# Two layers and a second block on one core: the low part of X moved to VectorE, and the experts' own rows worked out before the shared ones

## The chip, the cores and the metric

The kernel runs on one core of a Trainium2 chip. The metric is the time of one execution in microseconds (us); lower is better. Engines: TensorE (PE) multiplies matrices, VectorE (DVE) and ScalarE (ACT) work elementwise, GpSimd (POOL) does the same more slowly and also issues DMAs, SyncE (SP) issues most of the DMAs. Engines wait for each other by semaphores only.

## The reference

Everything is float32. A sequence of 256 tokens of width 1024 goes through two layers of a first block, each attention, layer norm, a mixture of experts and layer norm again, and then through a second block of two layers (MLPs, an mLSTM, a Mamba mixer). The change is in the mixture of experts alone, which runs once in each of the two first layers:

```
g_logits = x @ w_group + b_group                 # 4 groups; the best one is taken
e_logits = x @ w_expert + b_expert               # 16 experts; the two best in that group
gate = softmax(top_logit) * g_w
order tokens by expert, pad each expert's tokens to whole blocks, gather their rows of x
ys = (silu(xs @ w1[e]) * (xs @ w3[e])) @ w2[e]   # 16 experts, 1024 -> 512 -> 1024
out[token] = sum of its two rows, weighted by gate
```

## The kernel before

Tokens lie on the 128 partitions in two tiles (`NT` = 2). A product that must be exact is made from two halves: a high part, rounded to the fast 32-bit format of TensorE, and a low part, which is the rest; `L509`, `L510` and `L511` are the three matmuls of such a product.

After the layer norm, X is transposed on TensorE and split into `XTh` (ScalarE, L709) and `XTl` (VectorE, L721). The router's product (24 matmuls, L509 to L511) gives the 20 logits in transposed form. VectorE copies them out (`rowT`, L2109), TensorE turns them back (L2059), and VectorE picks the group and the two experts of each token with a long row of very small operations (L2111 to L2138). `choose` (L2099 to L2105) is called three times there: it marks the first best entry of a row. TensorE then counts, with matrices of ones, which place each token has in its expert (L2064 to L2068).

From the places VectorE computes slot rows. Each of the 16 experts owns a block of 64 rows; what is beyond 64 goes into 7 shared blocks (`N_OVER`), at a row that needs a running sum over the experts (L2167, L2168). Slots 0 to 511 are group 0 and 512 to 1023 group 1 (own blocks); the 448 slots of the shared blocks are group 2. The groups are gathered in the order 0, 2, 1.

The gather is a matmul with a 0/1 matrix `pick`: `choose_slots` compares a ramp of slot numbers with each token's rows (L1416, L1419) and signals `pick_ready`. For each group and each of 8 column blocks j of X, TensorE runs 4 matmuls, two tiles by `Xh` and `Xl` (L1247), into one of two PSUM banks, j even and j odd. ScalarE moves the even bank out (L1360), VectorE the odd one (L1427, `move`). From j = 2 on TensorE waits until the bank has been moved, so j = 3 waits for VectorE's first `move`.

`Xh` and `Xl` are the two parts of X for this gather, with the columns in another order, so that each is read with a step of 8 elements. Before, ScalarE writes `Xh` in one instruction (L2074) and GpSimd writes `Xl` in two (L1201).

The order of the work is written out by hand for each engine; there is no scheduler. VectorE's order before is: transposes of X, logits, choice, all slot rows, `choose_slots(0)`, `choose_slots(1)`, `over_vector` (which weights the shared blocks need, L2205 to L2219), `move(0)`, `choose_slots(2)`, `move(1)`, `move(2)`. The weights of the experts (L1262, L1285 and the shared ones L1298, L1320) are loaded by SyncE; three pieces before the gather, the fourth when all of the gather has been moved out, and the others as buffers come free.

Of the kernel before, what the change touches and what calls it, by code (L numbers as in the profile page):

```python
# [152 lines left out]
def build(nc, A, out):  # L153
    S, D = A["x"].shape[1:]
    L = A["w_in"].shape[0]
    NT = S // P
    KD = D // P
# [14 lines left out]
    with ctx:  # L172
# [22 lines left out]
        X = sb("X", [P, NT, D])  # L195
# [59 lines left out]
        rank = sb("rank", [P, 16])  # L255
# [936 lines left out]
        def over_pool(pool, l):  # L1192

            up = [A[n].rearrange("l e (r j) n -> (l e r) (j n)", j=4) for n in ("w1", "w3")]
            down = A["w2"].rearrange("l e (r q) n -> (l e r) (q n)", q=2)

            root_pool(pool, 4)
            root_pool(pool, NT)
            pool.wait_ge(xh_ready, l + 1)
            for tt in range(NT):  # L1200
                last = nc.gpsimd.tensor_tensor(Xl[:, tt, :, :], X[:, tt, :].rearrange("p (f j) -> p j f", j=KD),  # L1201
                                               Xh[:, tt, :, :].bitcast(F32), ALU.subtract)
            last.then_inc(xl_ready, 1)
            pool.wait_ge(over_rows, l + 1)
            if l + 1 < L:
                nc.gpsimd.tensor_copy(wr_h[:, 0, :, :], wr_h[:, l + 1, :, :].bitcast(F32))
                nc.gpsimd.tensor_copy(wr_l[:, 0, :, :], wr_l[:, l + 1, :, :].bitcast(F32)).then_inc(params_ready, 1)
            for o in range(N_OVER):
                for c in range(6):
                    n = (l * N_OVER + o) * 6 + c  # L1210
                    if o == 0 and c == 2:
                        pool.wait_ge(gather_act, 12 * (l + 1))
                        pool.wait_ge(gather_dve, 12 * (l + 1))
                    if n >= 3:
                        pool.wait_ge(over_used, n - 2)
# [14 lines left out]
            root_pool(pool, NT)  # L1230

        def expert_tensor(pe, t):
            for g, of in enumerate(GROUPS):
                n = 64 * N_OVER if of == 2 else 512
                pe.wait_ge(pick_ready, t.group.at(1))
                if g == 0:
                    pe.wait_ge(xh_ready, t.block.at(N_BLOCKS, per=N_BLOCKS))
                    pe.wait_ge(xl_ready, t.block.at(N_BLOCKS, per=N_BLOCKS))
                for j in range(KD):
                    if g > 0 or j >= 2:  # L1240
                        if j % 2 == 0:
                            pe.wait_ge(gather_act, t.gathered.at(j // 2))
                        else:
                            pe.wait_ge(gather_dve, t.gathered.at(j // 2))
                    for tt in range(NT):
                        for x in (Xh, Xl):
                            last = nc.tensor.matmul(ps[:, 2 + j % 2, 0:n], x[:, tt, j, :], pick[:, g % 2, tt, 0:n],  # L1247
                                                    start=(tt == 0 and x is Xh), stop=(tt == NT - 1 and x is Xl))
                    last.then_inc(gather_to_act if j % 2 == 0 else gather_to_dve, 1)
                t.add(group=1, gathered=4)  # L1250
# [154 lines left out]
                    over_store(f // 2)  # L1405
            t.add(block=N_BLOCKS, even=8, odd=8, fixed=E, chunk=6 * N_OVER, over=N_OVER)

        def expert_vector(dve, t, l, first, second):
            TT, TS, STT = nc.vector.tensor_tensor, nc.vector.tensor_scalar, nc.vector.scalar_tensor_tensor
            dve.wait_ge(slots_ready, t.block.at(N_BLOCKS, 16, N_BLOCKS))  # L1410
            slot = kv_all[:, 0:512]
# [15 lines left out]
                    nc.vector.tensor_copy(XG[GROUPS[g]][:, 2 * i + 1, 0:n], ps[:, 3, 0:n]).then_inc(gather_dve, 1)  # L1427

            choose_slots(0)
            choose_slots(1)  # L1430
            over_vector(dve, t, l)
            move(0)
# [638 lines left out]

        def route_scalar(act, t):
            turn_scalar(act, t, x_groups(X)[1])
            nc.scalar.copy(Xh[:, :, :, :], X[:, :, :].rearrange("p t (f j) -> p t j f", j=KD)).then_inc(xh_ready, 1)  # L2074
            g = small[:, 1, 0:8]
            act.wait_ge(dve_did, t.dve_step.at(2))
            nc.scalar.activation(g, g, ACT.Exp).then_inc(act_did, 1)
            d = small[:, 2, 0:2]
            act.wait_ge(dve_did, t.dve_step.at(4))
            nc.scalar.activation(d, d, ACT.Exp).then_inc(act_did, 1)  # L2080
            t.add(pe_step=3, act_step=2, dve_step=4)

        def route_vector(dve, t, l):
# [7 lines left out]
            score, one, other = view(7, 16), view(8, 16), view(9, 16)  # L2091
            gsum = view(10, 1)
            wide_ = lambda a, n: a.to_broadcast([P, NT, n])
            ranks = lambda n: rank[:, 0:n].unsqueeze(1).to_broadcast([P, NT, n])
            TT, TS = nc.vector.tensor_tensor, nc.vector.tensor_scalar

            def choose(dst, values, best, n):

                TT(dst, values, wide_(best, n), ALU.is_ge)  # L2099
                dve.drain()  # L2100
                TT(dst, dst, ranks(n), ALU.mult)
                dve.drain()
                nc.vector.tensor_reduce(top, dst, AX, ALU.max)
                dve.drain()
                TT(dst, dst, wide_(top, n), ALU.is_equal)  # L2105
                dve.drain()

            dve.wait_ge(pe_did, t.pe_step.at(1))
            nc.vector.tensor_copy(rowT[0:20, 1, :], ps[0:20, 0, 0:S]).then_inc(dve_did, 1)  # L2109
            dve.wait_ge(pe_did, t.pe_step.at(2))  # L2110
            TT(lg, ps[:, 1, 0:40].rearrange("p (t n) -> p t n", t=NT),  # L2111
               b_router[:, l, :].unsqueeze(1).to_broadcast([P, NT, 20]), ALU.add)
# [38 lines left out]
            dve.wait_ge(pe_did, t.pe_step.at(3))  # L2151
            place, count = ps[:, 2, 0:32].rearrange("p (t e) -> p t e", t=NT), ps[:, 2, 32:48]
            beyond, at_row, work = (by_tile_of(route[:, 32 * i:32 * (i + 1)]) for i in (1, 2, 3))
            n_over, sum_a, sum_b, before, first_row = (route[:, 128 + 16 * i:144 + 16 * i] for i in range(5))
            ranked = rank[:, 0:16]
            TS(beyond, place, 64.0, None, ALU.is_gt)
            TS(n_over, count, 64.0, None, ALU.is_gt)
            TS(first_row, ranked, -64.0, 1023.0, ALU.mult, ALU.add)
            dve.drain()
            nc.vector.scalar_tensor_tensor(n_over, count, 128.0, n_over, ALU.is_gt, ALU.add)  # L2160
            dve.drain()
            nc.vector.scalar_tensor_tensor(n_over, count, 192.0, n_over, ALU.is_gt, ALU.add)
            TT(at_row, place, first_row.unsqueeze(1).to_broadcast([P, NT, 16]), ALU.add)
            dve.drain()
            src, dst = n_over, sum_a
            for k in (1, 2, 4, 8):
                nc.vector.tensor_copy(dst[:, 0:k], src[:, 0:k])  # L2167
# [14 lines left out]
            TT(work, one, at_row, ALU.mult)  # L2182
            TT(beyond, other, at_row, ALU.mult)
            dve.drain()
            row_of = route[:, 208:212]
            nc.vector.tensor_reduce(row_of[:, 0:NT].unsqueeze(2), work, AX, ALU.add)
            nc.vector.tensor_reduce(row_of[:, NT:2 * NT].unsqueeze(2), beyond, AX, ALU.add)
            dve.drain()
            nc.vector.tensor_copy(y_row[:, :, :].rearrange("p k t -> p (k t)"), row_of)
            for g in (1, 2):  # L2190
                TS(route[:, 208 + 4 * g:212 + 4 * g], row_of, 512.0 * g, None, ALU.subtract)
            t.add(pe_step=3, act_step=2, dve_step=4)
            return first, second

        def over_vector(dve, t, l):
            TT, TS = nc.vector.tensor_tensor, nc.vector.tensor_scalar
# [26 lines left out]
        def by_tile_of(a):  # L2223
            return a.rearrange("p (t e) -> p t e", t=NT)
# [29 lines left out]
        def first_layer_vector(dve, t, l):  # L2254
            attention_prepare_vector(dve, t, l)
            softmax_heads_vector(dve, t, l)
            attention_finish_vector(dve, t, l)
            layer_norm_vector(dve, t)
            first, second = route_vector(dve, t, l)
            expert_vector(dve, t, l, first, second)  # L2260
            layer_norm_vector(dve, t)


# [1382 lines left out]
```

## Time and profile before

| | us |
|---|---|
| median of 3 timed runs | 2580.89 (2580.89 to 2583.08) |
| the profiled execution | 2582.16 |
| its span, first to last instruction | 2580.3 |
| PE busy | 2236.1 (87%) |
| DVE busy | 1153.5 (45%) |
| ACT busy | 819.7 (32%) |
| POOL busy | 222.0 (9%) |

The span holds the whole program. The stage that the change touches, from the transposes of X to the end of the gather, lies at about 342 to 400 us in the first layer and at about 998 to 1055 us in the second. Busy shares are means over stages with different limits; here only the waits inside this stage matter.

### The profile page before, as it was taken

How to read it: one execution, taken by the hardware profiler on the slowest of the kernel's cores; microseconds unless marked ns; L12 is line 12 of the kernel's file. 1: busy time of each engine (PE TensorE's matmuls, PEld its weight loads, DVE VectorE, ACT ScalarE, POOL GpSimd, SP SyncE). 2: the span in 40 equal slices, each digit the busy share in tenths (PEclk: the TensorE clock that was granted, in tenths of full speed). 3: DMA queues.
4: the chain of work that ended last, by engine and by line, in shares of the span. 5: the costliest groups of instructions: out<-in, count | busy, mean ns of one | idle time of the engine just before them, and what ended most of it. 6: DMA issues, size and time to landing. Idle time of an engine off the chain costs nothing.

```text
span 2580.3 us, 29453 instructions
## 1 busy us (share of the span) xinstructions
PE 2236.1 (87%) x10942; PEld 1534.3 (59%) x10942; DVE 1153.5 (45%) x1577; ACT 819.7 (32%) x1069; POOL 222.0 (9%) x259
## 2 busy tenths in 40 slices
PE   5897659999498866899949997979989989898998
PEld 4773244443277424444317886768867868676787
DVE  2733351000374345200025555475565566767555
ACT  2333211000143231100013434443333344494443
POOL 4000011111000000132210001010010010001000
PEclk9989679999798867999979998889989999998999
DMA  9429628999442882799965554345545535324553
GB/s 175 142 94 359 213 102 326 417 413 397 135 152 86 310 294 102 295 415 413 415 235 180 185 173 154 116 139 179 180 156 178 190 131 178 131 83 138 163 193 116
DMA packets 213823, 545.14 MB, mean 211 GB/s; under 512 B 25084, under 2 KB 40540, under 8 KB 188224
## 3 DMA queue, kind: packets, MB, share of 16 engines
q1 hardware_dynamic: 187456, 507.74, 54.7%
q0 software_dynamic: 18320, 22.55, 3.6%
q10 hardware_dynamic: 7920, 13.18, 1.4%
q8 instruction: 76, 1.25, 0.2%
q14 instruction: 51, 0.42, 0.0%
HBM read 611.92 MB, written 13.25 MB: 242 GB/s over the span
## 4 chain that ended last, share of the span: by engine, by line
issue 42%; PE 18%; DMA 4%; DVE 2%; POOL 2%; POOLq 1%; ACT 1%; DVEq 0%; ACTq 0%; SPq 0%
PE ps L1262 4%; DMA ring<-in_ada_w 3%; PE ps L1285 2%; PE ps L509 2%; PE ps L510 2%; PE ps L511 2%; PE ps L1298 2%; POOL rs L2281 1%; PE ps L977 1%; PE ps L1320 1%; DMA proj<-in_w 1%; POOLq L2280 1%; PE ps L1247 1%; DVE w_lo L487 0%; ACT w_hi L480 0%
## 5 line engine op out<-in xcount | busy, mean ns | idle before, releaser
L487 DVE TENSOR_TENSOR w_lo<-ring,w_hi 128x2048 fp32r<-128x2048 f32 (+4 forms) x232 | 502.5, 2168 | 503.4 <-ACT w_hi L480 498.7
L480 ACT CAST w_hi<-ring 128x2048 fp32r<-128x2048 f32 (+4 forms) x232 | 418.9, 1807 | 721.4 <-PE ps L511 656.5
L509 PE MATMUL ps<-w_hi,XTh 128*128 128x512 f32 (+4 forms) x1328 | 522.4, 393 | 27.0 <-DVE w_lo L487 14.8
L510 PE MATMUL ps<-w_lo,XTh 128*128 128x512 f32 (+4 forms) x1328 | 514.1, 387 | 0.0
L511 PE MATMUL ps<-w_hi,XTl 128*128 128x512 f32 (+4 forms) x1328 | 513.2, 386 | 0.0
L509 PEld LDWEIGHTS ps<-w_hi,XTh 128*128 128x128 f32 x1328 | 257.7, 194 | 86.2 <-issue 15.0
L511 PEld LDWEIGHTS ps<-w_hi,XTl 128*128 128x128 f32 x1328 | 256.6, 193 | 52.0
L510 PEld LDWEIGHTS ps<-w_lo,XTh 128*128 128x128 f32 x1328 | 257.8, 194 | 48.1
L977 PE MATMUL ps<-ring,mid 128*32 128x512 f32 x576 | 106.0, 756 | 55.1 <-DMA ring<-in_ada_w 39.7
L509 PE MATMUL ps<-w_hi,hTh 128*128 128x512 f32 x320 | 125.0, 391 | 0.0
L511 PE MATMUL ps<-w_hi,hTl 128*128 128x512 f32 x320 | 124.7, 390 | 0.0
L510 PE MATMUL ps<-w_lo,hTh 128*128 128x512 f32 x320 | 124.7, 390 | 0.0
L1441 DVE TENSOR_TENSOR feat<-feat,ps 128x256 f32<-128x256 f32 x32 | 13.5, 421 | 223.3 <-ACT feat L1367 223.3
L1262 PE MATMUL ps<-moe_w,proj 128*64 128x512 f32 x416 | 93.8, 594 | 4.6 <-DMA moe_w<-in_w 2.6
L2322 PE MATMUL ps<-ident,Y 128*128 128x128 f32 x96 | 23.4, 426 | 83.6 <-DVE Y L2357 83.6
L1447 DVE COPY feat<-ps 128x256 f32<-128x256 f32 x32 | 13.6, 425 | 170.5 <-PE ps L1269 170.5
L2279 POOL TENSOR_SCALAR rs<-small 128x1 f32<-128x1 f32 x24 | 16.5, 689 | 830.5 <-ACTq L2274 829.8
L1262 PE MATMUL ps<-moe_w,feat 128*64 128x512 f32 x384 | 87.6, 600 | 0.0
L933 DVE SCALAR_TENSOR_TENSOR Y<-ps,Y 128x512 f32<-128x512 f32 x96 | 65.7, 688 | 33.7 <-PE ps L511 33.3
L1285 PE MATMUL ps<-moe_w,feat 128*64 128x512 f32 x352 | 79.6, 594 | 0.0
L977 PEld LDWEIGHTS ps<-ring,mid 128*32 128x32 f32 x576 | 15.2, 120 | 108.2 <-DMA ring<-in_ada_w 73.3
L698 PE MATMUL ps<-ident,X 128*128 128x128 f32 x64 | 15.7, 427 | 66.6 <-DVEq L819 39.6
(521 smaller groups left out, 2991.2 us busy)
## 6 DMA issues: line engine op xcount, KB each, us to landing
moe_w<-in_w SPq DMA_DIRECT2D x144, 1024.0 KB, 9.8
ring<-in_ffn_w SPq DMA_DIRECT2D x128, 1024.0 KB, 5.1
ring<-in_ada_w SPq DMA_DIRECT2D x72, 1024.0 KB, 7.0
proj<-in_w SPq DMA_DIRECT2D x48, 1024.0 KB, 9.9
ring<-in_w_in SPq DMA_DIRECT2D x24, 1024.0 KB, 5.8
ring<-in_mb_w_in SPq DMA_DIRECT2D x20, 1024.0 KB, 5.1
ring<-in_ml_w_in SPq DMA_DIRECT2D x12, 1024.0 KB, 5.2
ring<-in_w_out SPq DMA_DIRECT2D x8, 1024.0 KB, 6.7
```

Source lines behind the costliest of these rows:

```text
L480: nc.scalar.copy(w_hi[:, i, 0:n], ring[:, j, 0:n]).then_inc(hi_ready, 1)
L487: nc.vector.tensor_tensor(w_lo[:, i, 0:n], ring[:, j, 0:n], w_hi[:, i, 0:n].bitcast(F32), ALU.subtract).then_inc(raw_used, 1)
L509: nc.tensor.matmul(out, sh, mh, start=start, stop=False)
L510: nc.tensor.matmul(out, sh, ml, start=False, stop=False)
L511: return nc.tensor.matmul(out, sl, mh, start=False, stop=stop)
L933: nc.vector.scalar_tensor_tensor(yy, ps[:, 6 + tt, :], weight(tt), yy, ALU.mult, ALU.add).then_inc(y_used, 1)
L977: done_ = nc.tensor.matmul(ps[32 * j:32 * j + 32, 7, :], c_wide[:, feature, at_column:at_column + 32], piece[:, q, :], start=start, stop=stop)
L1247: last = nc.tensor.matmul(ps[:, 2 + j % 2, 0:n], x[:, tt, j, :], pick[:, g % 2, tt, 0:n], start=(tt == 0 and x is Xh), stop=(tt == NT - 1 ...
L1262: last = nc.tensor.matmul(ps[64 * hf:64 * hf + 64, f % 2, :], columns[:, j, :], w[:, :, c:c + 256], start=(j == 0), stop=(j == KD - 1))
L1285: last = nc.tensor.matmul(ps[64 * nh:64 * nh + 64, 6 + f % 2, :], hT[:, q, hf * 64:(hf + 1) * 64], fixed_w[u % 4][:, hf, c:c + 512], start ...
L1298: last = nc.tensor.matmul(ps[64 * hf:64 * hf + 64, 2 + m, 0:256], columns[:, j, :], over_w[n % 3][:, at_:at_ + 256], start=(j == 0), stop= ...
L1320: last = nc.tensor.matmul(ps[64 * nh:64 * nh + 64, 5, :], hT[:, q, hf * 64:(hf + 1) * 64], over_w[n % 3][:, c:c + 512], start=(hf == 0 and ...
```

## The change

GpSimd no longer computes the low part `Xl`. ScalarE writes `Xh` in two instructions, one for each tile of tokens, and signals each. VectorE computes the two halves of `Xl`, one before it waits for the router's product and one right behind the copy `rowT`. `choose` compares and multiplies in one instruction for each tile where it used two instructions over both tiles. The slot rows are computed in two parts: first those that hold if a token lies in its expert's own block (a row beyond gets 4096 added, which no ramp matches), then `choose_slots(0)`, and only then, in `shared_rows_vector`, the running sum and the rows with the shared blocks, ahead of `choose_slots(1)`.

```diff
-            pool.wait_ge(xh_ready, l + 1)
-            for tt in range(NT):
-                last = nc.gpsimd.tensor_tensor(Xl[:, tt, :, :], X[:, tt, :].rearrange("p (f j) -> p j f", j=KD),
-                                               Xh[:, tt, :, :].bitcast(F32), ALU.subtract)
-            last.then_inc(xl_ready, 1)
...
             choose_slots(0)
+            shared_rows_vector(dve, one, other)
+            dve.drain()
             choose_slots(1)
             over_vector(dve, t, l)
             move(0)
...
-            nc.scalar.copy(Xh[:, :, :, :], X[:, :, :].rearrange("p t (f j) -> p t j f", j=KD)).then_inc(xh_ready, 1)
+            for tt in range(NT):
+                nc.scalar.copy(Xh[:, tt, :, :], X[:, tt, :].rearrange("p (f j) -> p j f", j=KD)).then_inc(xh_ready, 1)
...
-                TT(dst, values, wide_(best, n), ALU.is_ge)
-                dve.drain()
-                TT(dst, dst, ranks(n), ALU.mult)
+                for tt in range(NT):
+                    nc.vector.scalar_tensor_tensor(dst[:, tt, :], values[:, tt, :], best[:, tt, :], rank[:, 0:n],
+                                                   ALU.is_ge, ALU.mult)
                 dve.drain()
...
+            def low_part(tt):
+                dve.wait_ge(xh_ready, t.block.at(N_BLOCKS, 2, N_BLOCKS) - 1 + tt)
+                TT(Xl[:, tt, :, :], X[:, tt, :].rearrange("p (f j) -> p j f", j=KD),
+                   Xh[:, tt, :, :].bitcast(F32), ALU.subtract).then_inc(xl_ready, 1)
+
+            low_part(0)
             dve.wait_ge(pe_did, t.pe_step.at(1))
             nc.vector.tensor_copy(rowT[0:20, 1, :], ps[0:20, 0, 0:S]).then_inc(dve_did, 1)
+            low_part(1)
             dve.wait_ge(pe_did, t.pe_step.at(2))
...
+            TS(beyond, place, 64.0, None, ALU.is_gt)
+            TS(first_row, ranked, -64.0, 1023.0, ALU.mult, ALU.add)
+            TS(n_over, count, 64.0, None, ALU.is_gt)
+            dve.drain()
+            TT(at_row, place, first_row.unsqueeze(1).to_broadcast([P, NT, 16]), ALU.add)
+            nc.vector.scalar_tensor_tensor(n_over, count, 128.0, n_over, ALU.is_gt, ALU.add)
+            dve.drain()
+
+            nc.vector.scalar_tensor_tensor(work, beyond, 4096.0, at_row, ALU.mult, ALU.add)
+            nc.vector.scalar_tensor_tensor(n_over, count, 192.0, n_over, ALU.is_gt, ALU.add)
+            dve.drain()
+            own = [by_tile_of(small[:, 11, 32 * k:32 * k + 32]) for k in range(2)]
+            TT(own[0], one, work, ALU.mult)
+            TT(own[1], other, work, ALU.mult)
+            dve.drain()
+            for k in range(2):
+                nc.vector.tensor_reduce(route[:, 208 + 2 * k:210 + 2 * k].unsqueeze(2), own[k], AX, ALU.add)
+            dve.drain()
+            TS(route[:, 212:216], route[:, 208:212], 512.0, None, ALU.subtract)
...
+        def shared_rows_vector(dve, one, other):
...
             src, dst = n_over, sum_a
             for k in (1, 2, 4, 8):
...
-            row_of = route[:, 208:212]
+            row_of = route[:, 216:220]
...
             nc.vector.tensor_copy(y_row[:, :, :].rearrange("p k t -> p (k t)"), row_of)
-            for g in (1, 2):
-                TS(route[:, 208 + 4 * g:212 + 4 * g], row_of, 512.0 * g, None, ALU.subtract)
...
+            dve.drain()
+            TS(row_of, row_of, 1024.0, None, ALU.subtract)
```

The first place is on VectorE, behind the router's product; `rowT` is the copy of the logits, `small` and `rank` are the small operands of the choice. Before:

```order
L2109 COPY rowT<-ps 20x256
L2110 REGISTER_ALU
L2111 ISA
L2111 TENSOR_TENSOR small<-ps,b_router 128x40
L2114 TENSOR_REDUCE small<-small 128x2
L2099 TENSOR_TENSOR small<-small 128x8
L2101 TENSOR_TENSOR small<-small,rank 128x8
```

The same place in the changed kernel:

```order
L2107 TENSOR_TENSOR Xl<-X,Xh 128x1024
L2111 REGISTER_ALU
L2112 COPY rowT<-ps 20x256
L2106 REGISTER_ALU
L2107 TENSOR_TENSOR Xl<-X,Xh 128x1024
L2114 REGISTER_ALU
L2115 ISA
L2115 TENSOR_TENSOR small<-ps,b_router 128x40
L2118 TENSOR_REDUCE small<-small 128x2
L2097 SCALAR_TENSOR_TENSOR small<-small,rank 128x4 x2
```

One half of `Xl` now stands ahead of the copy and one between the copy and the first operation on the logits; compare and multiply have become one pair.

The second place is on VectorE too, from the last step of the rows to the first `move` (`COPY proj<-ps`, which TensorE's j = 3 waits for). Before:

```order
L2187 TENSOR_REDUCE route<-route 128x2
L2189 CAST y_row<-route 128x4
L2191 TENSOR_SCALAR route<-route 128x4 x2
L1410 ISA
L1416 TENSOR_SCALAR pick<-kv,route 128x512 x2
L1419 SCALAR_TENSOR_TENSOR pick<-kv,route,pick 128x512 x2
L1416 TENSOR_SCALAR pick<-kv,route 128x448 x2
L1419 SCALAR_TENSOR_TENSOR pick<-kv,route,pick 128x448 x2
L2205 TENSOR_TENSOR kv<-kv,route 128x112
...
L1427 COPY proj<-ps 128x512
```

In the changed kernel:

```order
L2178 TENSOR_SCALAR route<-route 128x4
L1405 ISA
L1411 TENSOR_SCALAR pick<-kv,route 128x512 x2
L1414 SCALAR_TENSOR_TENSOR pick<-kv,route,pick 128x512 x2
L2190 COPY route<-route 128x1
L2191 TENSOR_TENSOR route<-route 128x15
...
L2214 TENSOR_SCALAR route<-route 128x4
L1411 TENSOR_SCALAR pick<-kv,route 128x448 x2
L1414 SCALAR_TENSOR_TENSOR pick<-kv,route,pick 128x448 x2
L2226 TENSOR_TENSOR kv<-kv,route 128x112
...
L1422 COPY proj<-ps 128x512
```

The running sum and all that follows from it have moved from ahead of the first `pick` to between the first and the second. They still stand ahead of the first `move`.

## Rows read from the trace of the kernel before

**Rows 1.** Busy time by stretch: start and end, length, each engine, granted clock, DMA.

```profile
core 0: us, PE busy (x) PEld busy (x) DVE busy (x) ACT busy (x) POOL busy (x), PEclk, DMA share, GB/s
376.40:399.90 23.50, 21.31 (x89) 15.23 (x89) 10.71 (x17) 7.52 (x12) 2.74 (x4) 1.00 0.01 0
400.00:450.00 50.00, 49.06 (x270) 19.66 (x268) 3.78 (x9) 3.67 (x8) 8.06 (x8) 1.00 1.01 407
```

**Rows 2.** Timeline at the end of the router's product, first layer.

```profile
start us, us, engine line op out<-in xcount [idle before <-releaser]
347.53 3.93 ACT L2074 CAST Xh<-X 128x2048 fp32r<-128x2048 f32 x1
351.54 5.69 POOL L1201 TENSOR_TENSOR Xl<-X,Xh 128x1024 fp32r<-128x1024 f32 x2 [13.48 <-ACT Xh L2074]
353.27 0.41 DVE L2109 COPY rowT<-ps 20x256 f32<-20x256 f32 x1 [4.91 <-PE ps L511]
354.49 0.20 DVE L2111 TENSOR_TENSOR small<-ps,b_router 128x40 f32<-128x40 f32 x1 [0.81 <-PE ps L2059]
355.00 2.25 DVE L2099 TENSOR_TENSOR small<-small 128x8 f32<-128x8 f32 x1
357.80 0.17 DVE L2105 TENSOR_TENSOR small<-small 128x8 f32<-128x8 f32 x1
```

**Rows 3.** Timeline, the same in the second layer.

```profile
1006.73 5.69 POOL L1201 TENSOR_TENSOR Xl<-X,Xh 128x1024 fp32r<-128x1024 f32 x2 [13.47 <-ACT Xh L2074]
1010.27 2.18 DVE L2099 TENSOR_TENSOR small<-small 128x8 f32<-128x8 f32 x1
```

**Rows 4.** Timeline of VectorE in the choice of the first expert, first layer.

```profile
358.79 0.26 DVE L2125 TENSOR_TENSOR small<-small 128x16 f32<-128x16 f32 x2
359.13 0.19 DVE L2127 TENSOR_REDUCE small<-small 128x2 f32<-128x32 f32 x1
359.39 0.19 DVE L2099 TENSOR_TENSOR small<-small 128x32 f32<-128x32 f32 x1
359.92 0.19 DVE L2103 TENSOR_REDUCE small<-small 128x2 f32<-128x32 f32 x1
```

**Rows 5.** Timeline of VectorE in the slot rows, first layer.

```profile
364.98 0.19 DVE L2156 TENSOR_SCALAR route<-ps 128x32 f32<-128x32 f32 x1 [1.01 <-PE ps L2068]
...
365.41 0.17 DVE L2160 SCALAR_TENSOR_TENSOR route<-ps,route 128x16 f32<-128x16 f32 x1
365.66 0.18 DVE L2162 SCALAR_TENSOR_TENSOR route<-ps,route 128x16 f32<-128x16 f32 x1
...
366.00 0.15 DVE L2167 COPY route<-route 128x1 f32<-128x1 f32 x1
...
368.55 0.19 DVE L2182 TENSOR_TENSOR route<-small,route 128x32 f32<-128x32 f32 x1
...
369.27 0.17 DVE L2189 CAST y_row<-route 128x4 int32<-128x4 f32 x1
...
369.49 0.88 DVE L1416 TENSOR_SCALAR pick<-kv,route 128x512 fp32r<-128x512 f32 x2
```

**Rows 6.** Timeline from the first `pick` to TensorE's j = 3, first layer.

```profile
371.78 0.81 DVE L1416 TENSOR_SCALAR pick<-kv,route 128x448 fp32r<-128x448 f32 x2
...
371.92 0.79 PE L1247 MATMUL ps<-pick,Xh 128*128 128x512 f32 x1 [6.98 <-DVE pick L1419]
...
376.57 0.69 DVE L1427 COPY proj<-ps 128x512 f32<-128x512 f32 x1 [0.20 <-issue]
...
377.32 0.51 PE L1247 MATMUL ps<-pick,Xh 128*128 128x512 f32 x1 [0.31 <-DVE proj L1427]
```

**Rows 7.** Groups by shape: count, busy us, mean ns.

```profile
L480 ACT CAST w_hi<-ring 128x2048 fp32r<-128x2048 f32 x204 | 388.6, 1906 | 600.2 <-PE ps L511 535.4 <-DMA ring<-in_w_out 27.9 <-DMA ring<-in_w_in 27.8
L487 DVE TENSOR_TENSOR w_lo<-ring,w_hi 128x1024 fp32r<-128x1024 f32 x8 | 9.8, 1225 | 3.9 <-ACT w_hi L480 3.9
L1201 POOL TENSOR_TENSOR Xl<-X,Xh 128x1024 fp32r<-128x1024 f32 x4 | 11.4, 2864 | 26.9 <-ACT Xh L2074 26.9
```

**Rows 8.** Busy time by stretch around TensorE's pauses, columns as in rows 1.

```profile
119.58:122.39 2.81, 0.00 (x2) 0.00 (x1) 2.81 (x4) 2.38 (x2) 0.00 (x0) 1.00 0.00 0
354.35:362.60 8.25, 0.00 (x1) 0.00 (x0) 6.05 (x23) 0.21 (x1) 2.88 (x2) 0.59 0.00 1
111.39:117.02 5.63, 5.63 (x20) 5.27 (x20) 0.69 (x1) 0.59 (x1) 0.00 (x0) 0.50 0.34 122
298.25:301.30 3.05, 3.05 (x8) 0.55 (x8) 0.00 (x0) 0.00 (x0) 0.00 (x0) 0.50 0.76 292
371.90:376.40 4.50, 4.48 (x11) 3.52 (x12) 3.87 (x13) 0.58 (x1) 0.00 (x0) 0.50 0.00 0
```

**Rows 9.** Timeline of TensorE behind two pauses.

```profile
111.39 1.94 PE L621 MATMUL ps<-ident,proj 128*128 128x128 f32 x8 [3.39 <-DVE latent_l L723]
298.25 3.40 PE L977 MATMUL ps<-ring,mid 128*32 128x512 f32 x8 [2.78 <-DMA ring<-in_ada_w]
```

More of the change, by code:

```diff
@@ L1236, in expert_tensor @@
                 if g == 0:
-                    pe.wait_ge(xh_ready, t.block.at(N_BLOCKS, per=N_BLOCKS))
-                    pe.wait_ge(xl_ready, t.block.at(N_BLOCKS, per=N_BLOCKS))
+                    pe.wait_ge(xh_ready, t.block.at(N_BLOCKS, 2, N_BLOCKS))
+                    pe.wait_ge(xl_ready, t.block.at(N_BLOCKS, 2, N_BLOCKS))
                 for j in range(KD):
@@ L1406, in expert_scalar, with expert_vector @@
             t.add(block=N_BLOCKS, even=8, odd=8, fixed=E, chunk=6 * N_OVER, over=N_OVER)
-        def expert_vector(dve, t, l, first, second):
+        def expert_vector(dve, t, l, first, second, one, other):
             TT, TS, STT = nc.vector.tensor_tensor, nc.vector.tensor_scalar, nc.vector.scalar_tensor_tensor
@@ L2093, in route_vector @@
             wide_ = lambda a, n: a.to_broadcast([P, NT, n])
-            ranks = lambda n: rank[:, 0:n].unsqueeze(1).to_broadcast([P, NT, n])
             TT, TS = nc.vector.tensor_tensor, nc.vector.tensor_scalar
             def choose(dst, values, best, n):
-                TT(dst, values, wide_(best, n), ALU.is_ge)
-                dve.drain()
-                TT(dst, dst, ranks(n), ALU.mult)
+                for tt in range(NT):
+                    nc.vector.scalar_tensor_tensor(dst[:, tt, :], values[:, tt, :], best[:, tt, :], rank[:, 0:n],
+                                                   ALU.is_ge, ALU.mult)
                 dve.drain()
@@ L2153, in route_vector @@
             beyond, at_row, work = (by_tile_of(route[:, 32 * i:32 * (i + 1)]) for i in (1, 2, 3))
+            n_over, _, _, _, first_row = (route[:, 128 + 16 * i:144 + 16 * i] for i in range(5))
+            ranked = rank[:, 0:16]
+            TS(beyond, place, 64.0, None, ALU.is_gt)
[16 more added lines that the diff above has]
+            TS(route[:, 212:216], route[:, 208:212], 512.0, None, ALU.subtract)
+            t.add(pe_step=3, act_step=2, dve_step=4)
+            return first, second, one, other
+        def shared_rows_vector(dve, one, other):
+            TT, TS = nc.vector.tensor_tensor, nc.vector.tensor_scalar
+            beyond, at_row, work = (by_tile_of(route[:, 32 * i:32 * (i + 1)]) for i in (1, 2, 3))
             n_over, sum_a, sum_b, before, first_row = (route[:, 128 + 16 * i:144 + 16 * i] for i in range(5))
             ranked = rank[:, 0:16]
[L2156 to L2164, printed above, removed]
             src, dst = n_over, sum_a
@@ L2189, in route_vector @@
             nc.vector.tensor_copy(y_row[:, :, :].rearrange("p k t -> p (k t)"), row_of)
-            for g in (1, 2):
-                TS(route[:, 208 + 4 * g:212 + 4 * g], row_of, 512.0 * g, None, ALU.subtract)
-            t.add(pe_step=3, act_step=2, dve_step=4)
-            return first, second
+            dve.drain()
+            TS(row_of, row_of, 1024.0, None, ALU.subtract)
         def over_vector(dve, t, l):
@@ L2258, in first_layer_vector @@
             layer_norm_vector(dve, t)
-            first, second = route_vector(dve, t, l)
-            expert_vector(dve, t, l, first, second)
+            first, second, one, other = route_vector(dve, t, l)
+            expert_vector(dve, t, l, first, second, one, other)
             layer_norm_vector(dve, t)
```

## Prediction

> **What bounds the kernel now.** I read the busy shares first, then the busy time by stretch, then the timelines of the stage in question. TensorE is the engine that sets the end in the expert phase: in the 50 us behind the gather it is busy for 49.06 us at the full clock [rows 1]. That phase starts when the gather ends, and so do the loads that it still needs (the fourth weight piece waits for the last `move`). A microsecond gained or lost at the end of the gather is therefore a microsecond of the program, once in each of the two layers. Ahead of the gather TensorE mostly waits for VectorE: for 6.98 us before the first gather matmul, and for 0.31 us before j = 3, whose releaser is VectorE's first `move` [rows 6]. That small second wait matters most. It says that from there on the pace is set by the first `move`, not by the first `pick`: TensorE starts j = 0 at 371.92 and could have gone on with j = 3 0.31 us before it did. Behind that wait the gather runs without a long gap, 21.31 us busy of 23.50 [rows 1].
>
> So the sum is made for one instant, the start of VectorE's first `move` (376.57) and TensorE's j = 3 behind it (377.32), and then once more for the speed at which TensorE goes on from there.
>
> **The change, part by part, for one layer.**
>
> *GpSimd leaves the stage: about -2.05.* The first operation of `choose`, on 8 elements, takes 2.25 us; its twin of the same shape takes 0.17 [rows 2]. It ends at 355.00 + 2.25 = 357.25, and GpSimd's `Xl` ends at 351.54 + 5.69 = 357.23. In the second layer it takes 2.18 us and ends at 1012.45, GpSimd at 1012.42 [rows 3]. Two equal coincidences: an operation with both inputs in SBUF is held until GpSimd is through, while L2111, which has one input in PSUM, runs beside it in 0.20 us. Without GpSimd's work it costs 0.17, so the gain is 2.08 in one layer and 2.01 in the other. I see no reason for it to stay.
>
> *VectorE computes `Xl`: +1.0.* The first half waits for the first half of `Xh`. ScalarE starts at 347.53 and needs 3.93 us for both [rows 2], so half is there at about 349.5 and the second at 351.5. The first subtraction lies in VectorE's idle time before `rowT` (4.91 us until 353.27) and costs nothing for any price up to 3.7 us. The second starts behind the copy `rowT`, at about 353.60, and what queues behind it is L2111, which started at 354.49 and with it the whole choice. Its price isn't in the trace. From below there is a subtraction of the same size without a step, 1225 ns; from above GpSimd's own, 2864 ns [rows 7]. The read with a step of 8 elements is seen on ScalarE: 3.93 us for 2048 elements against 1906 ns without a step [rows 2, 7], a factor of 2.06. I take 2.0 us, ScalarE's time for half of the same data. So L2111 starts at about 353.60 + 2.0 - 0.1 = 355.5 (a small operation starts a little before the one ahead of it ends) in place of 354.49: +1.0. By the bounds it is +0.25 to +1.9.
>
> ScalarE's row shows that each element costs more when the next one is 32 bytes away. The Trainium skill, "SBUF — State Buffer", section "Door 1: The DMA port swizzle", says that SBUF is read at full rate only within lines of 16 bytes and that crossing into a new line costs extra; the Trainium skill, "VectorE: DVE Perf Modes", section "Mode 1× (REGULAR) — the baseline", says that odd strides merely put VectorE into its plain mode, in which a float32 operation with two inputs is anyway. By the second rule the subtraction would stay near 1.2 us and the term would be +0.25; by the first it is the +1.0 that I take. ScalarE's row agrees with the first, and no row of before shows VectorE.
>
> *`choose`: -0.3.* A step of one operation over 32 elements and the drain behind it takes 0.265 us (359.39 to 359.92 is two) [rows 4]. Two steps, 0.53, become one step of a pair. A pair without scalars from memory takes 0.34 (358.79 to 359.13). The new pair reads its scalar from a tile, which I put at up to 0.1 more. Three calls, each 0.09 to 0.19 less: -0.3 in all, bounds 0 and -0.6.
>
> *Own rows first: -2.60 for `pick`, +1.17 for the first `move`.* Before, 364.98 to 369.49 is 4.51 us from the counts to the first comparison [rows 5]. Now there are: three operations (0.43), three steps of two each (0.34, 0.34, and 0.36 for the two products), two reductions (0.36; products and reductions together are 368.55 to 369.27), one small operation (0.08). That is 1.91, so the first `pick` comes 2.60 earlier. What was taken out now follows `choose_slots(0)`: from the running sum to the end of the reductions 366.00 to 369.27, 3.27 us, and then the conversion and the last subtraction, each now with a drain behind it, 0.25 + 0.25 (the pitch of a single step, 365.41 to 365.66) [rows 5]. That is 3.77. All of it stands ahead of the first `move`, with `choose_slots(1)` and `over_vector` still between (371.78 to 376.57) [rows 6]. So the first `move` shifts by 3.77 - 2.60 = +1.17 relative to the counts. The products and the reductions are simply made twice. GpSimd's indirect loads of the first two shared pieces, which wait for `over_vector`, shift as little and aren't needed until well into the expert phase.
>
> *Sum at the first `move`:* -2.05 + 1.0 - 0.3 + 1.17 = -0.18 us, with ends -1.2 and +1.0.
>
> *TensorE's clock behind the new wait: +2.25.* TensorE now starts the gather 2.05 - 1.0 + 0.3 + 2.60 = 3.95 us earlier, at about 368.0. It can do j = 0 to 2, 12 matmuls; at the lower clock 11 of them fill the 4.50 us from 371.90 to 376.40 [rows 8], so it is through in about 5.1 us, at 373.1. Then it waits for the first `move` until about 377.1: 4.0 us idle where there were 0.31. Before, it had just reached the full clock at that point and kept it to the end of the gather [rows 1]. What a pause does is in rows 8 and 9: after 2.81 us idle the clock was still 1.00; in the 8.25 us idle from 354.35 it averaged 0.59, so it fell within it. Behind the pause of 3.39 us the next 5.63 us ran at 0.50, behind one of 2.78 us the next 3.05 us did [rows 8, 9]. I expect 0.50 again behind a pause of 4.0 us, for as long as those stretches: 3.05, 5.63, and 4.50 for the gather's own start, mean 4.4. Work at half speed for 4.4 to 4.5 us costs half of that, 2.25 us, ends 1.5 and 2.8. Nothing covers it, since each j needs the bank of the one before the last.
>
> The rows show a fall of the clock behind such pauses; the Trainium skill, "TensorE: Matmul & The Clock Gate", section "HAM oscillation — how this bites in real kernels", warns that each wait for data that is long enough makes the next batch start cold, so that the warm-up is paid again every time. By that rule it is the loss just priced; without it the change is near zero.
>
> **Total.** Per layer -0.18 + 2.25 = +2.07, for two layers +4.1 us. The profiled execution was 2582.16, its span 2580.3, which gives 2586.3 on its own basis. The median of the timed runs is 1.27 lower, 2580.89, so I predict 2585.0. A measurement of this kernel tells about 0.2%, 5.2 us, from no change (its own three runs spread over 2.2). So the likeliest outcome is formally no change, on the slow side.
>
> **Rivals.**
>
> *The clock is kept, or given back at once.* For it: a pause of 2.81 us left it at 1.00. Against it: the new pause is 1.2 us longer than that. The time is 2580.89 - 0.4 = 2580.5; with the low part at its cheapest price 1.5 less, 2579.0. Chance 0.15.
>
> *Slower.* The clock stays low for longer in the gather, because TensorE's work there has small gaps (21.31 us busy of 23.50). The price is half of each microsecond at 0.50. With 9 us of it in each layer, -0.4 + 9.0 = +8.6, 2589.5. It decides from 5.6 us per layer on: -0.4 + 5.6 = +5.2. The stretch of 5.63 us speaks for it, the gather's own 4.50 us against it; a low part at GpSimd's price would push the same way by 1.8. Chance 0.20, and the upper part of my own case, another 0.10, crosses the line too.
>
> *Faster.* The early `pick` carries through: TensorE's start 3.95 us earlier is passed on, because the wait for the first `move` isn't what it seems, or because the gather works off its backlog faster than its moves. Then it is 2 x 3.95 = 7.9 less, 2573.0. Against it: j = 3 had the `move` as its named releaser at a distance of 0.06 us from the copy's end (376.57 + 0.69 = 377.26, start 377.32). Chance 0.10.
>
> My own case has 0.55, 2582 to 2587.5 by itself. The range of all, with no more than 2 in 10 outside, is 2578.5 to 2588.5. Faster by more than 0.2%: 0.10. Within it: 0.15 + 0.45 = 0.60. Slower: 0.20 + 0.10 = 0.30.
>
> **What the profile after would show.** L2097's first pair in tens of ns each and no operation of 2 us behind `rowT`. Two VectorE subtractions into `Xl` of about 2.0 us. The first `pick` comparison 1.9 us behind the counts. The first gather matmul about 4 us earlier than 371.92. Then a gap of TensorE of some 4 us, released by VectorE's copy into `proj`, at about 377.1, and the clock at 0.50 behind it for 3 to 6 us. The last `move` of the first layer about 2 us later than before. I'm wrong if that gap is under 2 us, if the clock behind it is 1.00, or if the gather ends earlier than it did.

## The result, and the profile after

| | before | changed |
|---|---|---|
| median of 20 timed runs, us | 2579.77 (2575.28 to 2583.08) | 2584.81 (2574.8 to 2595.13) |
| ratio to before | | 1.002, 95% interval 1.0011 to 1.0029 |
| span of the profiled execution, us | 2580.3 | 2585.8 |
| PE / DVE / ACT / POOL busy, us | 2236.1 / 1153.5 / 819.7 / 222.0 | 2243.2 / 1158.7 / 820.0 / 210.3 |

The changed kernel is slower by 0.2%, about 5 us; +4.1 us was forecast, 2585.0 us in all. With 20 runs in place of 3 the median of the kernel before is 1.1 us lower than the one that the forecast started from, so that the total hits 2584.81 more closely than the difference does. The page of the changed kernel:

```profile
span 2585.8 us, 29471 instructions
PE 2243.2 (87%) x10942; PEld 1542.3 (60%) x10942; DVE 1158.7 (45%) x1591; ACT 820.0 (32%) x1071; POOL 210.3 (8%) x255
```

The timeline behind the router's product, first layer, answers to [rows 2]:

```profile
346.59 4.05 ACT L2072 CAST Xh<-X 128x1024 fp32r<-128x1024 f32 x2
348.68 2.04 DVE L2107 TENSOR_TENSOR Xl<-X,Xh 128x1024 fp32r<-128x1024 f32 x1 [1.26 <-ACT Xh L2072]
352.18 0.41 DVE L2112 COPY rowT<-ps 20x256 f32<-20x256 f32 x1 [1.46 <-PE ps L511]
352.52 1.97 DVE L2107 TENSOR_TENSOR Xl<-X,Xh 128x1024 fp32r<-128x1024 f32 x1
354.43 0.18 DVE L2115 TENSOR_TENSOR small<-ps,b_router 128x40 f32<-128x40 f32 x1
354.92 0.36 DVE L2097 SCALAR_TENSOR_TENSOR small<-small,rank 128x4 f32<-128x4 f32 x2
355.35 0.16 DVE L2100 TENSOR_REDUCE small<-small 128x2 f32<-128x8 f32 x1
```

The held operation of 2.25 us is gone; the first one of the choice is now a pair of 0.36. The two subtractions take 2.04 and 1.97 us, the first inside VectorE's idle time (1.46 us of it are left), the second in front of the logits: 352.18 to 354.43 is 2.25 us where it was 1.22.

The slot rows and the two `pick` comparisons answer to [rows 5] and [rows 6]:

```profile
362.67 0.19 DVE L2160 TENSOR_SCALAR route<-ps 128x32 f32<-128x32 f32 x1 [1.01 <-PE ps L2065]
...
364.64 0.88 DVE L1411 TENSOR_SCALAR pick<-kv,route 128x512 fp32r<-128x512 f32 x2
365.60 1.41 DVE L1414 SCALAR_TENSOR_TENSOR pick<-kv,route,pick 128x512 fp32r<-128x512 f32 x2
366.93 0.15 DVE L2190 COPY route<-route 128x1 f32<-128x1 f32 x1
...
370.68 0.82 DVE L1411 TENSOR_SCALAR pick<-kv,route 128x448 fp32r<-128x448 f32 x2
...
375.47 0.69 DVE L1422 COPY proj<-ps 128x512 f32<-128x512 f32 x1 [0.20 <-issue]
```

From the counts to the first comparison it is 1.97 us, 4.51 before. The shared rows now fill 366.93 to 370.68, 3.75 us, and the first `move` starts at 375.47. Then TensorE's timeline, and the busy time by stretch around its pause, first and second layer:

```profile
367.26 0.77 PE L1242 MATMUL ps<-pick,Xh 128*128 128x512 f32 x1 [4.63 <-DVE pick L1414]
371.67 0.44 PE L1242 MATMUL ps<-pick,Xh 128*128 128x512 f32 x1
376.21 0.79 PE L1242 MATMUL ps<-pick,Xh 128*128 128x512 f32 x1 [3.87 <-DVE proj L1422]
1035.63 0.79 PE L1242 MATMUL ps<-pick,Xh 128*128 128x512 f32 x1 [4.16 <-DVE proj L1422]
```

```profile
core 0: us, PE busy (x) PEld busy (x) DVE busy (x) ACT busy (x) POOL busy (x), PEclk, DMA share, GB/s
372.35:376.20 3.85, 0.00 (x0) 0.00 (x0) 3.08 (x11) 0.58 (x1) 0.57 (x2) 0.87 0.00 0
376.21:381.92 5.71, 5.71 (x13) 4.46 (x14) 0.87 (x2) 0.59 (x1) 2.17 (x2) 0.50 0.02 0
382.00:399.90 17.90, 16.98 (x72) 12.36 (x70) 7.80 (x13) 5.50 (x10) 0.00 (x0) 1.00 0.01 1
1035.63:1040.90 5.27, 5.27 (x13) 4.17 (x14) 0.69 (x1) 0.59 (x1) 1.96 (x2) 0.51 0.66 218
```

TensorE starts the gather early, reaches the full clock, stands still for 3.87 and 4.16 us where it waited 0.31 and 0.24 before, and comes back at half speed for 5.7 and 5.3 us.

The rest of this text uses stretches between marks of TensorE, since they are free of what happens elsewhere: *logits* from the matmul that turns `rowT` back to the first one of the counts; *gather* from there to the first expert matmul. All are in us; two numbers are the two layers.

| | logits | gather |
|---|---|---|
| before | 8.89, 8.82 | 36.96, 36.98 |
| changed | 7.66, 7.65 | 40.55, 40.36 |
| difference | -1.2, -1.2 | +3.6, +3.4 |

Both layers together, 2.36 + 2.21 = 4.6 us more. That is inside the interval of the timed ratio (+2.8 to +7.5 us). What happens at the end of the gather is passed on: from the first expert matmul of the first layer (399.58 before, 400.86 changed) to the end of the last one with weights in `moe_w` (647.46 and 648.74) it is 247.9 us in both, and in the profiles of all eight experiments too. In the second layer the same stretch took 255.9 to 261.0 us, too wide a scatter to show it there.

The difference of the two profiled spans, 5.5, agrees with the 4.6 only by chance. Ahead of these marks the second layer of the changed kernel was 1.6 us faster (from the transposes of X to the turned `rowT` 9.65 us against 11.27 before), since there TensorE was at the full clock through the router's product. It looks like chance and not like the change: the same stretch took 9.1 to 9.6 us in one layer each of e1, e2, e3 and e7, and 11.0 to 11.7 us in all other layers. And from the first expert matmul of the first layer to the transposes of X in the second, where nothing was edited, the ten profiled executions of this study took 594.7 to 605.5 us.

### The profile page after: what moved, and what is told of

Its sections match the earlier page's. It is cut to its first block, busy times and chain, and to the rows that moved or that the text cites. A ratio compares the mean times of both kernels' runs of the same rounds, so it can differ in the third digit from the quotient of the medians.

```text
span 2585.8 us, 29471 instructions
## 1 busy us (share of the span) xinstructions
PE 2243.2 (87%) x10942; PEld 1542.3 (60%) x10942; DVE 1158.7 (45%) x1591; ACT 820.0 (32%) x1071; POOL 210.3 (8%) x255
## 4 chain that ended last, share of the span: by engine, by line
issue 42%; PE 19%; DMA 4%; DVE 2%; POOL 2%; ACT 1%; POOLq 1%; DVEq 0%; ACTq 0%; SPq 0%
PE ps L1257 4%; PE ps L1280 2%; DMA ring<-in_ada_w 2%; PE ps L509 2%; PE ps L511 2%; PE ps L510 2%; PE ps L1293 2%; PE ps L977 1%; POOL rs L2302 1%; PE ps L1315 1%; DMA proj<-in_w 1%; PE ps L1242 1%; POOLq L2301 1%; DVE w_lo L487 0%; ACT w_hi L480 0%
```

## The experiments

Each ratio is to runs of the kernel before made beside those of the experiment, not to the ones above; their median was 2582.56 us for e1, e2, e3 and e5 and 2582.09 us for e8. e4, e6 and e7 ran once each (2580.53, 2576.97 and 2576.51 us), which says nothing about differences of this size, so only their traces are read.

**e1: TensorE kept busy through the pause.** Added to the changed kernel:

```diff
+                        if g == 0 and j == 3:
+                            for k in range(16):
+                                nc.tensor.matmul(ps[:, 7, :], Xh[:, 0, k % KD, :], pick[:, 0, 0, :],
+                                                 start=True, stop=True)
                         if j % 2 == 0:
```

> The changed kernel with 16 extra matmuls into an unused PSUM bank in each layer, issued between j = 2 and the wait for VectorE's first move, so that TensorE works through its pause of 3.9 to 4.2 us. Their product is not used. Theory (the clock): the pause itself costs nothing more than the 0.16 us saved at the first move, and the loss is the 5.3 to 5.7 us at the lower clock behind it. With TensorE kept busy the clock stays at 1.00 behind j = 3, and the stretch from the first transpose of X to the first expert matmul in the first layer goes from 59.27 us to about 56.9; the time falls by 4 to 5 us against the changed kernel, to the kernel before within 0.1% (ratio 0.999 to 1.001). Rival (the wait, not the clock): the gather is late because VectorE's moves are late; the stretch stays at 59.3 and the ratio at 1.002.

Measured: logits 7.66, 7.66; gather 38.16, 38.20. Ratio 0.9993, interval 0.9981 to 1.0006. TensorE's timeline and the stretches around it:

```profile
372.56 3.89 PE L1238 MATMUL ps<-pick,Xh 128*128 128x512 f32 x16
376.91 0.50 PE L1246 MATMUL ps<-pick,Xh 128*128 128x512 f32 x1 [0.46 <-DVE proj L1426]
```

```profile
372.50:376.90 4.40, 3.95 (x17) 2.83 (x16) 3.63 (x12) 0.59 (x1) 0.58 (x2) 1.00 0.00 0
376.91:398.00 21.09, 20.18 (x84) 14.86 (x84) 8.77 (x14) 5.90 (x11) 2.16 (x2) 1.00 0.01 1
```

The first `move` is as late as in the changed kernel, and j = 3 starts at the same distance from the counts (15.9 us). Only the clock differs, 1.00 behind j = 3, and the gather is 2.4 and 2.2 us shorter. That is the price of the clock in these two pauses, by itself. What is left against before, 1.2 us, is the price of the later `move`. The stretch from the first transpose was 55.35 and 56.82 us; 56.9 was expected for the first, whose router's product happened to run faster.

**e2: the shared rows ahead of the first `pick` again.**

```diff
-            choose_slots(0)
             shared_rows_vector(dve, one, other)
             dve.drain()
+            choose_slots(0)
             choose_slots(1)
```

> The changed kernel with the shared rows worked out ahead of choose_slots(0) again, and all else as changed. Theory: the first pick comes 3.7 us later than in the changed kernel, the first move at the same instant (33.9 us behind the first transpose of X), so the pause at j = 3 shrinks to about 0.3 us, the clock is up when TensorE goes on, and the stretch to the first expert matmul is 56.9 us in place of 59.27; ratio to the kernel before about 1.000. Rival (the early pick is worth something by itself): the stretch becomes longer than 59.3 us and the ratio rises above 1.002.

Measured: logits 7.66, 7.67; gather 38.15, 38.15, its first matmul 3.75 us later behind the counts than in the changed kernel. The stretch from the first transpose is 56.96 us in the first layer, 56.9 was expected. Ratio 1.0002, interval 0.9984 to 1.0019. The wait at j = 3, from TensorE's timeline of the first layer (0.69 us in the second):

```profile
378.97 0.77 PE L1242 MATMUL ps<-pick,Xh 128*128 128x512 f32 x1 [8.38 <-DVE pick L1414]
384.18 0.50 PE L1242 MATMUL ps<-pick,Xh 128*128 128x512 f32 x1 [0.23 <-DVE proj L1422]
```

A `pick` that comes 3.75 us later costs nothing, and the gather ends 2.2 to 2.4 us sooner. So the early start is worth nothing in the changed order; it only makes the pause. The timed ratio alone couldn't have told this (its interval reaches 1.0019), the stretches do.

**e3: the moves put between VectorE's other steps.** In the changed kernel, with `move` taking a list of its parts:

```diff
             choose_slots(0)
             shared_rows_vector(dve, one, other)
             dve.drain()
+            move(0, (0,))
             choose_slots(1)
+            move(0, (1,))
             over_vector(dve, t, l)
-            move(0)
+            move(0, (2, 3))
             choose_slots(2)
```

> The changed kernel with VectorE's four moves of the first group put between its other steps: choose_slots(0), shared rows, move 0, choose_slots(1), move 1, over_vector, moves 2 and 3. Theory (the first move sets the pace): the pause at j = 3 goes, at most 1.5 us of waiting is left at j = 7, the clock rises once and stays, and the early pick is passed on: the stretch to the first expert matmul is about 54.2 us, 2.9 less than before and 5 less than changed; two layers make -5.8 us, ratio about 0.998. Rival (the gather is bound by TensorE's own clock and ends where it did): the stretch is 56.5 to 57.5 us and the ratio 1.000.

Measured: logits 7.66, 7.67; gather 35.79, 35.95. Ratio 0.9977, interval 0.9967 to 0.9987. TensorE's waits in the first layer:

```profile
369.54 0.77 PE L1242 MATMUL ps<-pick,Xh 128*128 128x512 f32 x1 [4.64 <-DVE pick L1414]
376.75 0.50 PE L1242 MATMUL ps<-pick,Xh 128*128 128x512 f32 x1 [0.53 <-DVE proj L1422]
380.06 0.50 PE L1242 MATMUL ps<-pick,Xh 128*128 128x512 f32 x1 [1.19 <-DVE proj L1422]
384.86 0.47 PE L1242 MATMUL ps<-pick,Xh 128*128 128x448 f32 x1 [0.91 <-DVE wide L1422]
```

j = 3 doesn't wait any more; j = 5 waits 0.53 and j = 7 1.19 us (in the second layer j = 7 alone, 1.18); the last line is j = 3 of the next group, whose wait of 0.91 us was there before too. By its logits and gather a layer is 1.2 + 1.1 = 2.3 us shorter than before, where 2.9 were expected: the size was a little off, the sign and the place right.

**e5: as e3, and the second half of the low part on GpSimd.**

```diff
+            pool.wait_ge(xh_ready, 2 * (l + 1))
+            nc.gpsimd.tensor_tensor(Xl[:, 1, :, :], X[:, 1, :].rearrange("p (f j) -> p j f", j=KD),
+                                    Xh[:, 1, :, :].bitcast(F32), ALU.subtract).then_inc(xl_ready, 1)
             pool.wait_ge(over_rows, l + 1)
...
-            low_part(1)
...
```

> As e3_moves_between, and the second half of the low part goes back to GpSimd, which starts when the second half of the high part is there (about 350.7 us) and is through at about 353.6, ahead of VectorE's first operation with both inputs in SBUF. Theory: VectorE is not held (no operation of 2 us in the choice), the operation on the logits starts about 1.0 us earlier than in the changed kernel, and the stretch is about 53.2 us; two layers make -7.8 us, ratio about 0.997. Rival: GpSimd holds VectorE's copy of the logits or its first choice operation again by 1 to 2 us, and the stretch is no shorter than that of e3_moves_between.

Measured: logits 6.66, 6.67; gather 35.81, 36.06. Ratio 0.9981, interval 0.9964 to 0.9997. GpSimd and VectorE in the first layer:

```profile
352.33 2.92 POOL L1200 TENSOR_TENSOR Xl<-X,Xh 128x1024 fp32r<-128x1024 f32 x1 [13.61 <-ACT Xh L2077]
355.03 0.20 DVE L2119 TENSOR_TENSOR small<-ps,b_router 128x40 f32<-128x40 f32 x1 [0.81 <-PE ps L2061]
355.55 0.36 DVE L2102 SCALAR_TENSOR_TENSOR small<-small,rank 128x4 f32<-128x4 f32 x2
```

GpSimd is through at 355.25, 0.3 us ahead of the first pair, and nothing is held. The logits take 1.0 us less, which is the price of the second subtraction on VectorE. By logits and gather a layer is 3.4 and 3.1 us shorter than before, 6.4 in both, where 7.8 were expected: again the sign and place were right and the size too large. The timed ratios of e3 and e5 (0.9977 and 0.9981) don't tell the two apart.

**e4: the low part on VectorE alone**, on the kernel before; its order and `choose` stay.

```diff
-            pool.wait_ge(xh_ready, l + 1)
-            for tt in range(NT):
-                last = nc.gpsimd.tensor_tensor(Xl[:, tt, :, :], X[:, tt, :].rearrange("p (f j) -> p j f", j=KD),
...
-            nc.scalar.copy(Xh[:, :, :, :], X[:, :, :].rearrange("p t (f j) -> p t j f", j=KD)).then_inc(xh_ready, 1)
+            for tt in range(NT):
+                nc.scalar.copy(Xh[:, tt, :, :], X[:, tt, :].rearrange("p (f j) -> p j f", j=KD)).then_inc(xh_ready, 1)
...
+            low_part(0)
             dve.wait_ge(pe_did, t.pe_step.at(1))
             nc.vector.tensor_copy(rowT[0:20, 1, :], ps[0:20, 0, 0:S]).then_inc(dve_did, 1)
+            low_part(1)
...
```

> The kernel before with one part of the change alone: the low part on VectorE and the high part in two instructions. Read is the stretch from the copy of the logits (its transpose on TensorE) to TensorE's counts, 8.89 and 8.82 us before, 7.66 and 7.65 changed. Theory: the held operation of 2.2 us goes (-2.05) and the second subtraction pushes the logits by 1.03, so 7.84 us; the remaining 0.18 of the changed kernel is the paired choice. Rival (the hold had another cause than GpSimd): the 2 us operation stays and the stretch is about 9.9.

Measured: logits 7.88, 7.88; gather 37.01, 37.03.

```profile
357.36 0.17 DVE L2095 TENSOR_TENSOR small<-small 128x8 f32<-128x8 f32 x1
```

The operation that had taken 2.25 us takes 0.17. The hold and the new subtraction together give -1.0; the remaining -0.22 of the changed kernel is the paired choice.

**e6: the low part read without a step**.

```diff
-                TT(Xl[:, tt, :, :], X[:, tt, :].rearrange("p (f j) -> p j f", j=KD),
+                TT(Xl[:, tt, :, :], X[:, tt, :].rearrange("p (j f) -> p j f", j=KD),
```

> The changed kernel with VectorE's low part reading X without a step, so that the low part of X has its columns in the wrong order. Theory (the step of 8 elements costs VectorE the extra): the two subtractions take about 1.22 us in place of 1.97 to 2.15, and the stretch from the transposed logits to the counts goes from 7.66 to about 6.9 us. Rival (the price is in the operation or in reading the high part just written): they stay at 2.0 us.

Measured: logits 6.90, 6.90. The groups by shape, e4 (the subtraction as in the changed kernel) and then e6:

```profile
L2106 DVE TENSOR_TENSOR Xl<-X,Xh 128x1024 fp32r<-128x1024 f32 x4 | 8.1, 2018 | 2.5 <-ACT Xh L2070 2.5
```

```profile
L2107 DVE TENSOR_TENSOR Xl<-X,Xh 128x1024 fp32r<-128x1024 f32 x4 | 4.9, 1214 | 2.5 <-ACT Xh L2072 2.5
```

2018 against 1214 ns: the step of 8 elements costs VectorE 0.8 us for 1024 elements, and the logits are shorter by the same 0.76.

This run shows something more, in a part that its edit doesn't touch. Its gather takes 39.57 and 39.53 us, 1.0 and 0.8 less than in the changed kernel, although its first matmul and j = 3 start at the same distances from the counts (6.95 and 15.90 us). TensorE waits 3.49 us for j = 3 in both layers. The rows are the first 12 matmuls of the first layer, then the stretch behind the pause in each layer (columns as in the table of stretches above):

```profile
361.72:366.95 5.23, 5.23 (x12) 3.77 (x12) 4.26 (x21) 0.59 (x1) 0.00 (x0) 0.50 0.00 0
370.67:374.19 3.52, 3.52 (x8) 2.78 (x9) 0.69 (x1) 0.00 (x0) 2.16 (x2) 0.52 0.04 0
1026.15:1029.62 3.47, 3.46 (x8) 2.77 (x9) 0.69 (x1) 0.00 (x0) 1.97 (x2) 0.52 0.50 132
```

Here the clock hadn't risen by the 12th matmul, and behind it the half speed lasted 3.5 us in place of 5.7 and 5.3. Against the gathers of e1 and e2 (38.15 to 38.20) the pause costs 1.4 us, not 2.2 to 2.4. So the price of a pause of this kind is not fixed, even for one order of work; what sets it wasn't tried.

**e7: GpSimd starts 2 us earlier**, on the kernel before: the high part in two instructions, GpSimd behind each.

```diff
-            pool.wait_ge(xh_ready, l + 1)
             for tt in range(NT):
+                pool.wait_ge(xh_ready, 2 * l + 1 + tt)
...
```

> The kernel before with the high part in two instructions and GpSimd starting its low part after the first of them, 2 us earlier. Theory (VectorE is held exactly until GpSimd is through): the first choice operation still ends with GpSimd, now some 12.8 us behind the first transpose in place of 14.7, so it takes about 0.3 us, and the stretch from the transposed logits to the counts is about 7.0 us in place of 8.89. Rival (the hold is a fixed cost of the first operation): it takes 2.2 us again, and the stretch stays 8.9.

Measured: logits 7.06, 9.09. In time order, first layer and second layer:

```profile
354.24 5.75 POOL L1201 TENSOR_TENSOR Xl<-X,Xh 128x1024 fp32r<-128x1024 f32 x2 [11.59 <-ACT Xh L2075]
359.60 0.42 DVE L2100 TENSOR_TENSOR small<-small 128x8 f32<-128x8 f32 x1
```

```profile
1005.43 5.81 POOL L1201 TENSOR_TENSOR Xl<-X,Xh 128x1024 fp32r<-128x1024 f32 x2 [11.43 <-ACT Xh L2075]
1008.82 2.44 DVE L2100 TENSOR_TENSOR small<-small 128x8 f32<-128x8 f32 x1
```

The first layer is as expected: GpSimd ends at 359.99 and VectorE's operation at 360.02. In the second layer the router's product was 2.1 us faster, VectorE came earlier, and was held for longer: GpSimd ends at 1011.24, VectorE at 1011.26. The expected number was missed there and the mechanism shown twice: the same operation takes 0.17, 0.42, 2.18, 2.25 or 2.44 us, and each time but the free one it ends within 0.03 us of GpSimd.

**e8: finer still.** As e5, with `move(0, (2,))` inside `over_vector`, behind its third drain, and:

```diff
-            choose_slots(2)
-            move(1)
+            choose_slots(2, (0,))
+            move(1, (0,))
+            choose_slots(2, (1,))
+            move(1, (1, 2, 3))
```

> As e5_moves_gpsimd (moves between VectorE's other steps, second half of the low part on GpSimd), and finer still: move 2 stands inside over_vector, and the first move of the second group inside choose_slots(2). Theory: TensorE's waits of 1.2 us at j = 7 and of 0.9 us at j = 3 of the second group go, and the stretch from the counts to the first expert matmul falls from 35.8 to about 34.0 us (36.96 before, 40.4 changed); both layers together 10 us less than before, ratio about 0.996. Rival (those waits only move, to the next bank): the stretch stays above 35 us and the ratio at 0.998.

Measured: logits 6.66, 6.66; gather 33.64, 33.60. Median 2575.26, ratio 0.9965, interval 0.9951 to 0.9979. Behind the counts TensorE's timeline has two waits left, ahead of the gather and ahead of the experts:

```profile
367.23 0.76 PE L1245 MATMUL ps<-pick,Xh 128*128 128x512 f32 x1 [4.63 <-DVE pick L1420]
393.92 1.51 PE L1260 MATMUL ps<-moe_w,proj 128*64 128x512 f32 x6 [0.97 <-DVE feat L1428]
```

By the stretches a layer is 2.2 + 3.3 = 5.5 us shorter than before, 11 in both, where 10 were expected; the timed interval, 5 to 13 us less, holds both. This version beats both kernels: the early `pick` is passed on once the moves keep up with it.

## Why the prediction was right

*GpSimd's hold: -2.05 forecast.* e4 shows the held operation at 0.17 us, e7 moves the end of the hold with GpSimd. That the hold comes from GpSimd is shown, and its size.

*The low part on VectorE: +1.0 forecast, price 2.0 us.* The subtraction took 1.97 to 2.15 us and the logits moved by 2.25 - 1.22 = 1.03. e6 shows that the step is the reason, as forecast. ScalarE's time was a lucky guide for the size: on VectorE the step costs a factor of 1.66 (2018 to 1214 ns), on ScalarE 2.06, and the two engines only happen to need the same 2.0 us for half of the data. Hold and subtraction together were forecast at -1.05 and measured at -1.0 (e4).

*`choose`: -0.3 forecast, -0.22 measured* (7.88 to 7.66). A pair that reads its scalar from a tile takes 0.43 to 0.45 us with its drain (354.92 to 355.35 in the trace above), where I had 0.34 and up to 0.1 more. On the 8 elements of the first call two steps had cost only 0.48 (L2101 starts at 357.32 and L2105, two steps on, at 357.80), so that call gained 0.05.

*First `pick` -2.60, first `move` +1.17.* The comparison came 2.54 us earlier and the shared rows took 3.75 us (3.77 forecast). Against before the gather was 1.2 us longer once the clock was taken out (38.16 to 38.20 against 36.96 and 36.98), by e1 and by e2.

*The clock: +2.25 forecast.* 2.4 and 2.2 us by e1 (40.55 to 38.16, 40.36 to 38.20). The mechanism is shown, but that the size fits so well is luck, for two errors cancelled. The stretch at half speed was forecast at 4.4 us and was 5.7 and 5.3 (the pause, forecast at 4.0 us, was 3.87 and 4.16). And its price isn't half of it, which would be 2.9 and 2.6. TensorE's 14th matmul from j = 3 on, in the changed kernel and in e1:

```profile
381.93 0.43 PE L1242 MATMUL ps<-pick,Xl 128*128 128x512 f32 x1
380.16 0.40 PE L1246 MATMUL ps<-pick,Xl 128*128 128x512 f32 x1
```

Thirteen matmuls take 5.72 us in the one (from 376.21) and 3.25 in the other (from 376.91), 2.47 less and not 2.86. At the full clock they start 0.23 us apart, more than half of the 0.43 at the lower one, and the first of j = 3 and of j = 5 is followed only after 0.34. And in e6 the same kind of pause cost 1.4 us; with that price the forecast would have been 0.85 us per layer too high.

*The total: +4.1 forecast, 4.6 in the stretches, about 5 timed.* The excess of the stretches is in the logits, 0.1 to 0.2 us per layer (1.2 us gained in place of 1.35: 0.08 of it in `choose`, the rest in what the hold and the second subtraction come to), and under 0.1 in the first `move`; the clock's two layers, 2.4 and 2.2, nearly balance. TensorE also starts the gather later behind the end of `pick`, by 0.25 us (365.60 + 1.41 = 367.01 to 367.26) in place of 0.05 (370.45 + 1.42 = 371.87 to 371.92 before), which no term of mine had. It costs nothing here, since TensorE waits for the `move` at j = 3 afterwards: in e4, where the gather also starts 0.17 us later behind the counts, it ends 0.05 us later.

*The rivals.* That the clock is kept fell with the first trace (0.50 behind the pause, in both layers). The row that spoke for it, the pause of 2.81 us that left the clock at 1.00 [rows 8], was read too short. The kernel before, right behind that pause (columns as above):

```profile
122.39:123.40 1.01, 1.01 (x7) 0.92 (x8) 1.01 (x2) 0.00 (x0) 0.00 (x0) 1.00 0.66 79
123.70:127.20 3.50, 3.50 (x9) 2.74 (x9) 3.35 (x9) 0.00 (x0) 0.00 (x0) 0.51 0.73 217
```

The clock fell there too, a little over 1 us after TensorE had gone on, and stayed down for 3.5 us. So the row was hardly a case for the rival. That the early `pick` carries through fell with e2: made 3.75 us later, it costs nothing. The rival of a longer stretch at the low clock was right about the length: in one layer it was past the 5.6 us at which I had put the 0.2% line, in the other short of it. But that line took half of the stretch as its price, and the measured price, 2.4 and 2.2 us, stayed below the 2.8 that it stood for.

## What to carry to other kernels

When work is moved ahead for an engine that waits, look for its next wait: here the first operand came 3.75 us earlier and the second, a bank to be emptied by the same VectorE, came 1.2 us later, so that the gain became a pause in the middle. A pause in the middle of TensorE's work can cost work at half speed behind it, on top of its own length: here 2.2 to 2.4 us where the full clock had just been reached, 1.4 us in e6 where it hadn't. Where a change is worth a few tenths of a percent, cut the trace at marks around the stage; parts that nobody touched moved here by more than the effect.

## What the hardware showed that I had not expected

- VectorE was held to the very end of GpSimd's instruction, by an operation on 8 elements. What read PSUM for one of its inputs, and a reduction with one input, ran beside it at their usual 0.20 and 0.16 us.
- In the kernels with the high part in two instructions TensorE starts the gather about 0.2 us later behind `pick` (9.47 to 9.49 us behind the counts in e4 and e7, 9.30 before). Its waits there count two signals per layer in place of one, both of them in e4 and only the one for `Xh` in e7; whether that is the reason wasn't tried.
- The clock can fall after a pause and not only in it: a little over 1 us behind one of 2.81 us, while TensorE was at work (the two rows above).
- Untouched parts of the program took from 594.7 to 605.5 us between the same two marks.
